# Expert gates applied at PSUM eviction, and a gather that adds, in one step of a hybrid transformer with a mixture of experts

**Profile.** How to read it: one execution, slowest core, us unless ns; L and a number is a source line. 1 busy time by engine, 2 the same in 40 slices (tenths; PEclk the granted TensorE clock), 3 DMA queues, 4 the chain that set the end, 5 groups by cost and what they waited for, 6 DMA issues and landing times.

```text
span 661.8 us, 11049 instructions
## 1 busy us (share of the span) xinstructions
PE 637.2 (96%) x3570; PEld 524.5 (79%) x3570; DVE 509.4 (77%) x750; ACT 403.0 (61%) x628; POOL 116.0 (18%) x183
## 2 busy tenths in 40 slices
PE   3999999999999999999999999999999999999993
PEld 0577767889999999888787888888888888888872
DVE  2667566757575766776679899898989999899995
ACT  5552113345555564763347498888888888888873
POOL 2042000166000000100014700000000000280341
PEclk9999999999999999999999999999999999999998
DMA  9975777549211135496398999999999999999776
GB/s 328 386 260 181 267 251 247 168 125 352 64 49 56 57 105 155 133 329 209 128 313 299 381 416 418 420 420 420 420 420 420 420 420 418 412 404 377 299 266 158
DMA packets 77275, 188.18 MB, mean 284 GB/s; under 512 B 7959, under 2 KB 29516, under 8 KB 77236
## 3 DMA queue, kind: packets, MB, share of 16 engines
q1 hardware_dynamic: 65120, 152.07, 61.9%
q0 software_dynamic: 7520, 22.49, 10.0%
q10 hardware_dynamic: 4598, 13.15, 4.9%
HBM read 166.13 MB, written 21.54 MB: 284 GB/s over the span
## 4 chain that ended last, share of the span: by engine, by line
PE 85%; DVE 5%; DMA 3%; SPq 2%; ACT 2%; issue 1%; POOL 1%; ACTq 0%; POOLq 0%; DVEq 0%
PE ps L2183 23%; PE ps L2203 12%; PE ps L1894 10%; PE ps L1918 8%; PE ps L1950 7%; PE ps L1922 5%; PE ps L1994 3%; PE ps L1971 3%; PE ps L1827 2%; PE ps L1985 2%; PE ps L2159 2%; SPq L471 2%; PE ps L1792 1%; PE ps L2220 1%; DMA qkv_mem<-in_w_mod 1%
## 5 line engine op out<-in xcount | busy, mean ns | idle before, releaser
L2183 PE MATMUL ps<-split_ring,split_rows 128*128 128x512 f32 x714 | 167.2, 392 | 0.4 <-DVE split_rows L1612 0.2
L1529 DVE TENSOR_TENSOR split_ring<-qkv_mem,split_ring 128x1024 fp32r<-128x1024 f32 x123 | 142.9, 1224 | 21.5 <-ACT split_ring L993 21.5
L2183 PEld LDWEIGHTS ps<-split_ring,split_rows 128*128 128x128 f32 x714 | 132.7, 188 | 28.8 <-DVE split_ring L1529 0.8
L993 ACT CAST split_ring<-qkv_mem 128x1024 fp32r<-128x1024 f32 x123 | 120.1, 1052 | 9.3 <-ACT catT_mem L1098 9.3
L1918 PE MATMUL ps<-split_rows,split_ring 128*128 128x384 f32 x288 | 87.1, 349 | 0.0
L2203 PE MATMUL ps<-split_ring,split_rows 128*128 128x512 f32 x360 | 86.4, 395 | 0.0
L2203 PEld LDWEIGHTS ps<-split_ring,split_rows 128*128 128x128 f32 x360 | 66.6, 188 | 13.7
L1922 PE MATMUL ps<-split_rows,split_ring 128*128 128x256 f32 x288 | 77.0, 280 | 0.0
L1529 DVE TENSOR_TENSOR split_ring<-raw_ring,split_ring 128x1024 fp32r<-128x1024 f32 x64 | 74.3, 1222 | 0.0
L1894 PE MATMUL ps<-split_ring,split_rows 128*128 128x512 f32 x288 | 68.0, 393 | 0.0
L993 ACT CAST split_ring<-raw_ring 128x1024 fp32r<-128x1024 f32 x64 | 62.4, 1047 | 1.1 <-DMA raw_ring<-in_w_exp_up 1.1
(11 more groups left out here) (372 smaller groups left out, 896.0 us busy)
## 6 DMA issues: line engine op xcount, KB each, us to landing
qkv_mem<-in_w_exp_gate SPq DMA_DIRECT2D x64, 512.0 KB, 8.3
qkv_mem<-in_w_exp_up SPq DMA_DIRECT2D x60, 512.0 KB, 7.1
raw_ring<-in_w_exp_down SPq DMA_DIRECT2D x60, 512.0 KB, 8.1
raw_ring<-in_w_mod SPq DMA_DIRECT2D x26, 512.0 KB, 4.6
qkv_mem<-in_w_mod SPq DMA_DIRECT2D x32, 256.0 KB, 7.1
expert_rows<-catT_mem ACTq DMA_DIRECT2D x14, 512.0 KB, 6.5
expert_rows<-work POOLq DMA_DIRECT2D x26, 256.0 KB, 5.9
raw_ring<-in_w_in SPq DMA_DIRECT2D x12, 512.0 KB, 6.3
```

Of the source, the lines that this page charges most:

```text
L993: nc.scalar.copy(moe_split(tile, j, r, 0), moe_raw(tile, j, r)).then_inc(S["hi"], 1)
L1529: tt(moe_split(tile, j, r, 1), moe_raw(tile, j, r), moe_split(tile, j, r, 0).bitcast(F32), ALU.subtract).then_inc(S["lo"], 1)
L2183: ins = mm(ps[:, j, :], rows[:, s, k * P:(k + 1) * P], moe_split(tile, j, k // 2, m)[:, (k % 2) * N:(k % 2 + 1) * N], start=(k == 0 and s ...
```

**Old kernel.**

| what | value |
|---|---|
| median of three runs | 664.24 us |
| span of the profiled execution | 661.8 us |
| TensorE (PE) matmul busy | 637.2 us, 96% |
| VectorE (DVE) busy | 509.4 us, 77% |
| ScalarE (ACT) busy | 403.0 us, 61% |
| GpSimd (POOL) busy | 116.0 us, 18% |
| PE busy between 400 and 600 us | 200.00 of 200.00 us |
| gathers at the end, from issue to landing | 6.0 to 7.0 us, median 6.3 us |

**Reference program.**

```python
# hier_moe: top-1 group of 4, then top-2 of its 4 experts; D_EXPERT = 512
wt, idx = lax.top_k(jax.nn.softmax(le_sel, axis=-1), TOP_K)
wt = wt / jnp.sum(wt, axis=-1, keepdims=True) * p_sel
gate = jnp.sum(jax.nn.one_hot(eidx, N_EXPERTS) * wt[..., None], axis=1)
for e in range(N_EXPERTS):
    a = jax.nn.silu(t @ p['w_eg'][e]) * (t @ p['w_eu'][e])
    y = y + gate[:, e:e + 1] * (a @ p['w_ed'][e])
...
x = x + gate2 * rmsnorm(hier_moe(h, p), p['g_post2'])
```

**Modification.** A table of gates by slot is made: GpSimd turns the existing comparison of slots with tile edges (`past`) into the gate of each (choice, tile), split in two parts, and `late_lists` carries it to slots along with what it carried before, 60 columns in place of 8. VectorE adds the two parts. ScalarE applies the gate as each tile leaves PSUM, so the stored rows are already scaled. GpSimd gathers the second choice of all five blocks first, then the first choice with an add onto the same rows, so `gated_row` and `row_sum` go. The last block's total is made by VectorE instead of by identity matmuls. `past` moves from the buffer of activated rows to a part of `x`. The core of the diff:

```diff
-        BY_PE = (2, 3, 4)
+        BY_PE = (2, 3)
...
-            pool.tensor_tensor(late_col(2), late_gates, late_col(1).bitcast(F32), ALU.subtract).then_inc(S["lists_in"], 1)
+            pool.tensor_tensor(late_col(2), late_gates, late_col(1).bitcast(F32), ALU.subtract)
+            pool.tensor_tensor(slot_gates[:, :, 1:GATES], past[:, :, 0:GATES - 1], past[:, :, 1:GATES], ALU.subtract)
+            plink(pool.tensor_scalar(slot_gates[:, :, 0:1], past[:, :, 0:1], -1.0, 1.0, ALU.mult, ALU.add))
+            plink(pool.tensor_tensor(slot_gates, slot_gates, per_choice(gate.rearrange("p j b -> p (j b)")), ALU.mult))
+            plink(pool.tensor_copy(gate_val[0], slot_gates))
+            pool.tensor_tensor(gate_val[1], slot_gates, gate_val[0].bitcast(F32), ALU.subtract).then_inc(S["lists_in"], 1)
...
+            def choice_rows(b, j, compute_op):
+                pool.indirect_dma_start(out=yg(b, 0), out_offset=None, in_=os_d[:, :],
+                                        in_offset=bass.IndirectOffsetOnAxis(ap=early_idx[:, j, turn_of(b):turn_of(b) + 1], axis=0),
+                                        compute_op=compute_op).then_inc(gathered[j][b], 16)
             for b in range(TB):
-                for j in (1, 0):
-                    pool.indirect_dma_start(out=yg(b, j), out_offset=None, in_=os_d[:, :],
...
+                choice_rows(b, 1, ALU.bypass)
+            for b in range(TB):
+                pool.wait_ge(gathered[1][b], 16)
+                choice_rows(b, 0, ALU.add)
...
-                nc.scalar.copy(ostage[p], psf[:, 2560:3584]).then_inc(S["o_act"], 1)
+                act.wait_ge(S["list_ready"], 2)
+                t = lin(tile, 1, 0)
+                gates = gate_of_slot[:, t:t + 1] if i is None else gate_of_slot[:, bass.ds(t, 1)]
+                nc.scalar.activation(ostage[p], psf[:, 2560:3584], ACT.Identity, scale=gates).then_inc(S["o_act"], 1)
...
-            past = act_rows[:, 0:2 * TB * LISTS].rearrange("p (m t) -> p m t", m=2 * TB)
+            dve.wait_ge(x_in[2], 48)
...
+            dve.wait_ge(S["row_copied"], 2)
+            tt(gate_of_slot, gate_parts[:, 0:GATES], gate_parts[:, GATES:2 * GATES], ALU.add).then_inc(S["list_ready"], 1)
...
+            def last_total(half):
+                b, cols = TB - 1, slice(half * N, (half + 1) * N)
+                dve.wait_ge(S["y_mm"], TB + half)
+                dve.wait_ge(gathered[0][b], 16)
+                tt(yg(b, 0)[:, cols], block_rows(b)[:, cols], yg(b, 0)[:, cols], ALU.add).then_inc(S["y_tot"], 1)
...
-            row_sum(0)
             last_lo(0)
-            row_sum(1)
             last_lo(1)
-            row_sum(2)
             row_total(0)
             row_total(1)
-            row_sum(3)
             row_out(0)
             row_out(1)
-            row_sum(4)
             row_out(2)
+            last_total(0)
+            last_total(1)
             row_out(3)
             last_out()
...
                 late_add(0, 4, (half,))
                 late_add(1, 4, (half,))
-                last_row_add(half)
```

More of the change, by code:

```diff
@@ L386, in build @@
         late_rows = [spl[:, 4, :, :], spl[:, 5, :, :]]
-        last_cols = small[:, 0:8].rearrange("p (q f) -> p q f", f=4)
         last_gate = small[:, 8:10]
@@ L390, in build @@
         LISTS = XS_TILES - 1
-        ROWS_STORED = 16
+        ROWS_STORED = 19
         tokid = iota[:, 16:26]
@@ L398, in build @@
         list_val = hs[:, 1, 2048:2308].rearrange("p (m t) -> p m t", m=2 * TB)
-        late_val = hs[:, 1, 2308:2388].rearrange("p (m f) -> p m f", m=2 * TB)
+        GATES = XS_TILES - 1
+        slot_val = x_rounded[:, 2112:2112 + 2 * TB * (8 + 2 * GATES)].rearrange("p (m f) -> p m f", m=2 * TB)
+        late_val = slot_val[:, :, 0:8]
+        gate_val = [slot_val[:, :, 8 + n * GATES:8 + (n + 1) * GATES] for n in range(2)]
         list_ps = ps[:, 7, 256:282]
-        late_ps = ps[:, 7, 282:290]
+        late_ps = ps[:, 7, 282:290 + 2 * GATES]
         EARLY = 3
@@ L443, in build @@
         late_mask, late_gates = (rw["R"][:, o:o + 20].rearrange("p (q m) -> p q m", q=2) for o in (10, 30))
+        slot_cols = rw["cmp"][:, 0:8 + 2 * GATES]
+        last_cols = slot_cols[:, 0:8].rearrange("p (q f) -> p q f", f=4)
+        gate_parts = slot_cols[:, 8:8 + 2 * GATES]
+        gate_of_slot = rw["o1"][:, 0:GATES]
+        past = xf[:, 2712:2712 + 2 * TB * LISTS].rearrange("p (m t) -> p m t", m=2 * TB)
+        slot_gates = xf[:, 1536:1536 + 2 * TB * GATES].rearrange("p (m t) -> p m t", m=2 * TB)
+        per_choice = lambda ap: ap.rearrange("p (m o) -> p m o", o=1).broadcast_to([P, 2 * TB, GATES])
         both_late = lambda ap: ap.rearrange("p (o m) -> p o m", o=1).broadcast_to([P, 2, 2 * TB])
@@ L764, in _ @@
             assert pool_links[0] == ROWS_STORED
+            def choice_rows(b, j, compute_op):
+                pool.indirect_dma_start(out=yg(b, 0), out_offset=None, in_=os_d[:, :],
+                                        in_offset=bass.IndirectOffsetOnAxis(ap=early_idx[:, j, turn_of(b):turn_of(b) + 1], axis=0),
+                                        compute_op=compute_op).then_inc(gathered[j][b], 16)
             for b in range(TB):
-                for j in (1, 0):
-                    pool.indirect_dma_start(out=yg(b, j), out_offset=None, in_=os_d[:, :],
-                                            in_offset=bass.IndirectOffsetOnAxis(ap=early_idx[:, j, turn_of(b):turn_of(b) + 1], axis=0)
-                                            ).then_inc(gathered[j][b], 16)
+                choice_rows(b, 1, ALU.bypass)
+            for b in range(TB):
+                pool.wait_ge(gathered[1][b], 16)
+                choice_rows(b, 0, ALU.add)
             for b in ADDED:
@@ L1141, in _ @@
             act.wait_ge(S["list_mm"], 2)
-            nc.scalar.copy(small[:, 0:8], late_ps).then_inc(S["row_copied"], 1)
+            nc.scalar.copy(slot_cols, late_ps).then_inc(S["row_copied"], 1)
             act.wait_ge(S["steer_ready"], 1)
@@ L1167, in last_hi @@
                 late_hi(1, slice(h * N, (h + 1) * N), ps[:, h, :])
-            def gated_row(b):
-                act.wait_ge(gathered[1][b], 16)
-                nc.scalar.activation(yg(b, 1), yg(b, 1), ACT.Identity, scale=gate[:, 1, turn_of(b):turn_of(b) + 1]).then_inc(S["yg1"], 1)
             def row_square(b):
@@ L1183, in last_square @@
             def last_square():
-                o = LAST_BANKS[TB - 1] * N
-                act.wait_ge(S["y_mm"], TB)
-                nc.scalar.activation(yg(TB - 1, 1)[:, 0:N], psf[:, o:o + N], ACT.Square, accum_out=half_sum).then_inc(S["yrt"], 1)
+                act.wait_ge(S["y_tot"], 3)
+                nc.scalar.activation(yg(TB - 1, 1)[:, 0:N], yg(TB - 1, 0)[:, 0:N], ACT.Square, accum_out=half_sum).then_inc(S["yrt"], 1)
                 act.wait_ge(S["yrt"], TB)
                 link(nc.scalar.activation(half_sum, half_sum, ACT.Identity, bias=epsc, scale=1.0 / D))
-                act.wait_ge(S["y_mm"], TB + 1)
-                nc.scalar.activation(yg(TB - 1, 1)[:, N:D], psf[:, o + N:o + D], ACT.Square,
+                act.wait_ge(S["y_tot"], 4)
+                nc.scalar.activation(yg(TB - 1, 1)[:, N:D], yg(TB - 1, 0)[:, N:D], ACT.Square,
                                      accum_out=ss4[:, TB - 1:TB]).then_inc(S["yrt"], 1)
@@ L1195, in _ @@
             late_hi(0, slice(0, D), psf[:, 5 * N:7 * N])
-            gated_row(0)
             last_hi(0)
-            gated_row(1)
             last_hi(1)
-            gated_row(2)
-            gated_row(3)
             row_square(0)
             row_square(1)
-            gated_row(4)
             row_square(2)
@@ L1679, in _ @@
             split_lo_moe((None, 1), 0, (2, 3))
-            expert_tile((None, 1))
+            aT_lo((None, 0))
+            split_lo_moe((None, 1), 1)
+            split_lo_moe((None, 1), 2)
+            gated((None, 1))
+            xT_lo((None, 2))
+            dve.wait_ge(S["row_copied"], 2)
+            tt(gate_of_slot, gate_parts[:, 0:GATES], gate_parts[:, GATES:2 * GATES], ALU.add).then_inc(S["list_ready"], 1)
             last = dve.value_load(steer[0:1, 29:30], min_val=NEXP // 2 - 2, max_val=MAX_PAIRS - 2)
@@ L1697, in _ @@
             dve.wait_ge(S["early_ready"], 1)
[L1699 to L1702, removed]
             def late_lo(q, n, cols, src):
@@ L1735, in last_out @@
                     dve.wait_ge(S["yrt"], TB + half)
-                    link(tt(yg(b, 0)[:, cols], block_rows(b)[:, cols], gate2[:, c, cols], ALU.mult))
+                    link(tt(yg(b, 0)[:, cols], yg(b, 0)[:, cols], gate2[:, c, cols], ALU.mult))
                 dve.wait_ge(S["yrt"], TB + 2)
@@ L2170, in late_lists @@
                 for m in range(2 * TB):
-                    ins = mm(late_ps, list_oh(m), late_val[:, m, :], start=(m == 0), stop=(m == 2 * TB - 1))
+                    ins = mm(late_ps, list_oh(m), slot_val[:, m, :], start=(m == 0), stop=(m == 2 * TB - 1))
                 ins.then_inc(S["list_mm"], 1)
```

(2 more changed lines are left out.)

**Effect.** Change in run time: +1.2%.

The changed kernel takes 672.43 us (671.93 to 672.83, four runs) against 664.06 us for the kernel before: 8.4 us more, a ratio of 1.0122 with a 95% interval of 1.0104 to 1.014. The profiled execution has a span of 670.3 us (its own time is 672.08 us), 8.5 us over the span before.

A forecast was written before the change was run, and what follows sets the result against it. The prediction took TensorE to set the time between routing and tail, busy throughout from 400 to 600 us. It summed 664.24 + 4.4 (middle) + 1.2 (half totals) + 0.3 (gathers) = 670.3, less about 0.6: 669.7 us, range 666.2 to 673.2.

The forecast's parts named there:

- the mechanism of the middle: Before the third tile: five new GpSimd operations delay the last gate's bias handling, then ScalarE, VectorE and TensorE; 4.4 us.
- TensorE stalls there by most of the 4.4 us, and nothing later wins it back: At the next tile's start: GpSimd's five added operations, estimated at 4.4 us, stall TensorE by most of that, never regained.
- The 0.6 us that the middle was to absorb: Taken off the 670.3 us sum, for delay from GpSimd's new operations that the middle may absorb: about 0.6 us.
- The late lists have room: In the middle: late lists, signalled at 365.1 us and multiplied at 375.2 us, have room for GpSimd's added operations.
- Two half totals then stand ahead of the third block's output, plus 1.2 us at the end: In the tail: two VectorE totals of 0.7 us move that output from 649.75 to near 650.95 us; 1.2 us.
- Slower landings of the gathers may cost another 0.3 us on average: In the tail: second gathers now add and are issued after all first ones; perhaps 0.3 us more.
- What the change was to take off the engines: In the tail: ScalarE's five gate scalings, VectorE's five row sums (1.28 us each) and two identity matmuls go.

**Why the time rose, and what the prediction had right and wrong.**

The main cause is program order on GpSimd. Five new operations (5.35 us by their rows) stand ahead of the fetch of the last norm's gate row; ScalarE waits for that row in program order, before it may cast the third tile's rows, and TensorE, which sets the time in the loop over the tiles, stands idle for 5.3 us. Put alone into the kernel before, these five operations cost 5.6 us (668.94 against 663.34 us). With the fetch issued ahead of them, the four operations on the gather indices put behind the write-back of the row, and all work kept, the changed kernel took 666.0 us, 0.45% over the kernel before in place of 1.22%. The second cause is the add in the gathers: with that left out too, the time was 663.99 us, a ratio of 1.0011 (0.9998 to 1.0023), so nothing clear of the noise is left for the table of gates, the gated evictions and the half totals.

The prediction was 669.7 us, in a range of 666.2 to 673.2 us; measured was 672.43 us. Slower was right, and so was the mechanism of the middle; several sizes were off, and two steps missed. That the time lies inside the range is in part luck: by the traces the terms that were missing or too small came to some 6.7 us, and 3.35 us that the prediction had not counted on came back at the end. Without these 3.35 us the change adds 11.85 us in the traces, which would make about 676 us.

- *TensorE stalls there by most of the 4.4 us, and nothing later wins it back.* Right in kind, up to the end of the loop: the five operations delay TensorE's next tile by way of the gate row. The operations took 5.35 us in place of 4.4 us. The estimate took them from the slope between two row lengths, but single ones took 0.41 to 1.59 us, and the one of 10 elements 1.19 us. The 0.6 us that the middle was to absorb was not seen: TensorE waited 5.3 us, and its third tile started 6.3 us later.
- *The late lists have room.* Right: TensorE had no wait for these small matmuls, which carry the gates from tokens to slots.
- Missed, and put at nothing in the sum: what the stall does to TensorE's clock. The granted clock was 0.50 after the 5.3 us of idleness, until between 395 and 396 us, and the loop, from the third tile's first matmul to the last tile's down matmuls, took 250.80 us in place of 248.50 us. With unused matmuls put into the stall, the clock stayed at 1.00 and the loop took 248.48 us. The loss differed between executions: 2.3 us, 1.3 us in another one of the same kernel, and 1.0 us with GpSimd's operations alone; in the last two, where the tile began 0.8 us earlier, the clock rose between 392 and 393 us. In total times the matmuls brought 1.7 us between medians, with intervals that touch, so its share of the 8.4 us is not settled. The Trainium skill, in "TensorE: Matmul & The Clock Gate", section "What's actually happening", says that "the default state is throttled, and activity releases the throttle"; the trace agrees, at 0.50 after the stall and 1.00 again once matmuls had run.
- *Two half totals then stand ahead of the third block's output, plus 1.2 us at the end.* Right as far as VectorE's last instruction: 1.05 us by the two traces.
- *Slower landings of the gathers may cost another 0.3 us on average.* This is the term that was mis-sized, and no row stood behind the 0.3 us: it was 2.2 us. The adding gather of block 2, a block whose total TensorE makes, landed 9.0 us after its issue (644.54 to 653.54 us, by the chain of waits), and TensorE waited 2.0 us for it. With the second gather overwriting instead of adding, in the kernel whose gate row is fetched first, that wait was gone and the time fell from 666.0 to 663.99 us. The Trainium skill, in "DMA: Bandwidth & Descriptors", section "Rules for kernel authors", says of an accumulating DMA that it reads its destination and writes it later; that fits the landings here, a median of 7.3 us with the add and 6.5 us without.
- Missed: a shift of VectorE's last instruction was taken to shift the end as much. In the traces, VectorE's last instruction starts 11.85 us later and the span ends only 8.5 us later, so some of the delay was won back. 1.9 us of the difference is the last output's landing (2.6 us in place of 4.5 us), which no longer ran beside others; that this is why it was quicker is read from the traces and not shown, and the other 1.4 us stays open. With GpSimd's five operations alone, and the tail as it was, this stretch was already 1.5 us shorter than in the kernel before.
- The sum was also added 0.16 us too high: 664.24 + 4.4 + 1.2 + 0.3 is 670.14, where the prediction has 670.3.

What the change was to take off the engines did not help: the five scalings, the five row sums and the last block's two identity matmuls do not stand on the chain of work that ended last in the kernel before, which runs over TensorE's other matmuls until 648.25 us and then over the norm and output of the last two blocks. Applying the gate at eviction cost the loop nothing: with it, but with the gate row fetched first and no add, so that TensorE waited only 0.9 us ahead of the loop, the loop took 248.49 us, against 248.50 us before.

**What to carry to other kernels.**

Before adding small operations to an engine that is idle most of the time, look for the transfer that follows them in its program and ask who waits for it in order: issue such a transfer first, do the work while it is under way, and put what nobody waits for behind the transfer that somebody does. A sum moved into the DMA is taken off an engine but not off the path; its landing has to be early enough. An idle stretch of TensorE can cost more than its length, so look at the granted clock behind it.

**What the runs showed of the hardware that was not expected.**

- Adding transfers moved fewer bytes in the same busy time. From 646 to 664 us the changed kernel's DMA engines were busy nine tenths or more in every slice at about 200 GB/s; in the loop they moved up to 420 GB/s. In two kernels that differ in the add alone, the second gathers moved 164 to 201 GB/s with it and 381 to 423 GB/s without it (640 to 643 us). The changed kernel's slices of 640 to 671 us:

```profile
DMA  9699999999999999999999999999999669208800
GB/s 169 233 359 402 243 180 185 185 196 185 211 196 169 201 201 190 211 211 201 222 206 211 180 201 201 206 217 206 217 196 227 127 217 418 85 0 338 338 0 0
```

- One and the same GpSimd operation (128x250 subtraction) took 1.59 us in the changed kernel and 0.65 us where the fetch was issued ahead of it; a cast of 260 elements took 0.41 to 1.47 us.
- Issuing a second gather kept GpSimd for 1.53 to 2.37 us with the add and for 0.94 to 1.32 us without it, in the same two kernels.
